# An eight-core encoder trunk: the set-up, the first front and the loads ahead of the mixers rearranged

**Profiler page.** How to read it: one execution, slowest core, us unless ns; L and a number is a source line. 1 busy time by engine, 2 the same in 40 slices (tenths; PEclk the granted TensorE clock), 3 DMA queues, 4 the chain that set the end, 5 groups by cost and what they waited for, 6 DMA issues and landing times.

```text
span 3117.3 us, 37173 instructions; the slowest of 8 cores (3095.5 to 3117.3 us)
## 1 busy us (share of the span) xinstructions
PE 2613.1 (84%) x12405; PEld 1192.5 (38%) x12405; DVE 1687.0 (54%) x2144; ACT 1179.5 (38%) x1634; POOL 236.6 (8%) x410
## 2 busy tenths in 40 slices
PE   4756758947999899988979779749999999999996
PEld 2422324523443343433434334414433444444443
DVE  4654625645577655556365646555577654244243
ACT  2232325524655523233322454516665323133121
POOL 1101100110000010000000000100000000000000
PEclk7988879968999999998999889869999999999997
DMA  6857577451322245353453764452231353334454
GB/s 205 261 174 207 174 157 153 117 128 47 69 42 60 62 72 143 62 110 59 97 124 66 194 142 110 123 127 33 60 72 33 86 116 83 63 66 81 95 104 112
DMA packets 174906, 334.43 MB, mean 107 GB/s; under 512 B 42680, under 2 KB 95744, under 8 KB 168576
## 3 DMA queue, kind: packets, MB, share of 16 engines
q0 software_dynamic: 62272, 175.93, 28.8%
q1 hardware_dynamic: 112448, 156.12, 17.2%
HBM read 373.56 MB, written 75.60 MB: 144 GB/s over the span
## 4 chain that ended last, share of the span: by engine, by line
PE 61%; DVE 13%; ACT 8%; DMA 7%; issue 6%; SPq 3%; POOLq 1%; DVEq 1%; ACTq 0%; POOL 0%
PE ps L791 14%; PE ps L805 11%; PE ps L662 10%; PE ps L668 5%; PE ps L495 4%; PE ps L680 4%; PE ps L724 2%; PE ps L587 2%; DVE arena L1181 2%; DMA yscr<-arena 1%; ACT arena L1027 1%; DVE arena L1193 1%; ACT arena L841 1%; DMA arena<-adaw 1%; DVE arena L1281 1%
## 5 line engine op out<-in xcount | busy, mean ns | idle before, releaser
L662 PE MATMUL ps<-arena 128*128 128x512 bf16 x2048 | 488.5, 381 | 19.2 <-ACT arena L991 19.2
L805 PE MATMUL ps<-arena 128*128 128x512 bf16 x2048 | 461.8, 385 | 42.0 <-DVE arena L1600 41.2
L791 PE MATMUL ps<-arena 128*128 128x512 bf16 x2048 | 447.4, 379 | 16.2 <-DVE arena L1586 16.2
L1125 ACT ACTIVATE arena<-ps 128x512 f32<-128x512 f32 x256 | 153.4, 600 | 449.8 <-PE ps L791 440.9
L1586 DVE SCALAR_TENSOR_TENSOR arena<-ps,arena 128x512 bf16<-128x512 f32 x256 | 176.9, 692 | 257.9 <-ACT arena L1125 257.5
L805 PEld LDWEIGHTS ps<-arena 128*128 128x128 bf16 x2048 | 199.5, 99 | 295.9 <-issue 68.9
L991 ACT ACTIVATE arena<-ps,arena 128x512 f32<-128x512 f32 x256 | 174.2, 689 | 357.5 <-PE ps L662 333.4
L662 PEld LDWEIGHTS ps<-arena 128*128 128x128 bf16 x2048 | 198.4, 98 | 269.7 <-issue 35.7
L791 PEld LDWEIGHTS ps<-arena 128*128 128x128 bf16 x2048 | 198.9, 97 | 260.1 <-issue 20.6
L668 PE MATMUL ps<-arena 128*128 128x512 bf16 x1024 | 264.1, 379 | 31.7 <-DVE arena L1431 28.4
L1431 DVE SCALAR_TENSOR_TENSOR arena<-arena,ps 128x512 f32<-128x512 f32 x192 | 131.5, 685 | 205.6 <-ACT arena L991 103.0
(11 more groups left out here) (214 smaller groups left out, 3303.7 us busy)
## 6 DMA issues: line engine op xcount, KB each, us to landing
arena<-adaw POOLq DMA_DIRECT2D x48, 1024.0 KB, 8.5
arena<-wff POOLq DMA_DIRECT2D x72, 512.0 KB, 6.2
arena<-wff POOLq DMA_DIRECT2D x32, 1024.0 KB, 9.7
xscr<-arena SPq DMA_DIRECT2D x16, 1024.0 KB, 18.9
arena<-angscr SPq DMA_DIRECT2D x128, 128.0 KB, 3.8
arena<-yscr SPq DMA_DIRECT2D x32, 512.0 KB, 5.9
arena<-wgate POOLq DMA_DIRECT2D x64, 256.0 KB, 3.9
arena<-xscr SPq DMA_DIRECT2D x32, 512.0 KB, 4.5
```

Source lines behind the costliest of these rows:

```text
L662: mm = pe.matmul(banks[4 + t % 2], lhsT=B.wgb[w % 3][:, kc, :], rhs=B.hT[:, kc, tt * 512:(tt + 1) * 512], start=kc == 0, stop=kc == 7)
L791: mm = pe.matmul(banks[2 + g % 3], lhsT=B.w1b[fi % 2][:, kc, fc % 4 * 128:(fc % 4 + 1) * 128], rhs=B.h2[:, kc, t2 * 512:(t2 + 1) * 512], s ...
L805: mm = pe.matmul(banks[5 + o % 2], lhsT=B.w2b[di % 3][:, fc, :], rhs=B.f1[:, fc, t2 * 512:(t2 + 1) * 512], start=fc == 0, stop=fc == 15)
L1125: act.activation(out=B.fsq[g % 2], in_=banks[2 + g % 3], func=AF.Square).then_inc(f_act.sem, f_act.mark(l, g))
```

**Timings so far.**

| what | us |
|---|---|
| device time, median of 3 runs | 3306.99 |
| lowest and highest of them | 3131.16, 3410.72 |
| profiled execution, device time | 3118.9 |
| its span (slowest core) | 3117.3 |
| spans of its 8 cores | 3095.5 to 3117.3 |
| TensorE busy | 2613.1 (84%) |
| VectorE busy | 1687.0 (54%) |
| ScalarE busy | 1179.5 (38%) |

**Computes.**

```python
cond = jax.nn.silu(c)
for l in range(DEPTH):                       # DEPTH 2, SEQ 2048, D_MODEL 1024, BATCH 8
    mod = cond @ ada_w[l] + ada_b[l]         # ada_w[l]: 1024 x 6144
    sh1, sc1, g1, sh2, sc2, g2 = [m[:, None, :] for m in jnp.split(mod, 6, axis=-1)]
    h = rmsnorm(x, norm1_g[l]) * (1.0 + sc1) + sh1
    z = h @ w_in[l]
    zp, zs, zr, zg, zm = jnp.split(z, SPLITS, axis=-1)
    ya = pool_mixer(zp, ...)
    yb = ssm_mixer(zs, ...)                  # a complex diagonal state space model in both directions
    yc = rglru_mixer(zr, zg, ...)
    yd = gmlp_mixer(zm, ...)
    ys = jnp.stack([ya, yb, yc, yd], axis=2)
    proj = jnp.einsum('blkw,kwd->blkd', ys, w_branch[l])
    gates = jax.nn.sigmoid(h @ w_gate[l] + b_gate[l]).reshape(Bsz, L, N_BRANCH, D_MODEL)
    x = x + g1 * (jnp.einsum('blkd,blkd->bld', gates, proj) @ w_out[l])
    h2 = rmsnorm(x, norm2_g[l]) * (1.0 + sc2) + sh2
    x = x + g2 * (jnp.square(jax.nn.relu(h2 @ w_ff1[l])) @ w_ff2[l])
return rmsnorm(x, final_g)
```

**Patch.**

- Modulation: the rows go alternately to two PSUM banks (6 and 4) and through three SBUF rows. ScalarE copies them out, where VectorE did. The small matmuls of a row come two pieces later instead of one.
- Set-up: ScalarE copies both halves of the transposed x, where VectorE took one. The loads of x are issued by GpSimd, where SyncE did. The two parameter calculations of VectorE come first, and those of ScalarE for layer 0 are spread over three pieces.
- Prep: a quarter has 12 steps where it had 13. In a table step VectorE does all the arithmetic and ScalarE only the sine; ScalarE made one pass more before. 20 steps stand in the set-up, 28 in the front. The 15 small stores of a quarter (`k_d`) are spread over the four table steps.
- GpSimd has no wait at the join behind the set-up, and issues three modulation loads of layer 1 ahead of it. The weights `adaw`, and the parts of `w_in` that it loads, lie in DRAM so that a partition reads one contiguous run; the slices were strided.
- Front of layer 0: the projection of a tile comes after the third of its six modulation pieces, on two banks; it came behind the sixth, on three.
- Ahead of the join behind the front: SyncE issues the first loads of the mixer stage there (`sp_first`, `sp_units`), and GpSimd issues the loads of `wgm` and `wpo` before the last waits on prep.

```diff
             pv=dram_in(f"pv{l}", [PVROWS, 128]),
-            adaw=dram_in(f"adaw{l}", [D, 6 * D]),
-            win=dram_in(f"win{l}", [D, 3072]),
+            adaw=dram_in(f"adaw{l}", [24, 128, 2048]),
+            wpo=dram_in(f"wpo{l}", [128, 8 * 512]),
...
@@ -429,16 +429,19 @@
 
         def steps_at(n):
 
-            return range(4 * max(0, n - 3) // 3, 4 * max(0, n - 2) // 3) if n < 24 else range(n + 4, n + 5)
+            return range(6 * max(0, n - 7) // 5, 6 * max(0, n - 6) // 5) if n < 24 else range(20 + 7 * (n - 24) // 6, 20 + 7 * (n - 23) // 6)
 
         out_bank = (1, 6, 7)
+        def zs_bank(l, i):
+            return banks[2 + i % (2 if l == 0 else 3)]
 
         def prep_at(o):
 
...
@@ -486,20 +489,20 @@
             mm.then_inc(r_sum.sem, r_sum.mark(l, which, tt))
 
         def pe_mod(P, l, n):
+
             nb = 5 if l == 0 else 3
+            if n >= 2:
+                P.wait_ge(mod_ev, l, n - 2)
             if n < 24:
                 P.wait_ge(aq_in[n % nb], l, n)
-                if n > 0:
-                    P.wait_ge(mod_ev, l, n - 1)
                 for kc in range(8):
-                    mm = P.e.matmul(banks[6][0:1, 0:256], lhsT=B.cond[:, kc:kc + 1], rhs=B.awq[n % nb][:, kc, :], start=kc == 0, stop=kc == 7)
+                    mm = P.e.matmul(banks[6 - n % 2 * 2][0:1, 0:256], lhsT=B.cond[:, kc:kc + 1], rhs=B.awq[n % nb][:, kc, :], start=kc == 0, stop=kc == 7)
                 mm.then_inc(mod_mm.sem, mod_mm.mark(l, n))
-            if n > 0:
-                P.wait_ge(mod_ev, l, n - 1)
+            if n >= 2:
                 for c in range(2):
-                    k = (n - 1) * 2 + c
-                    mm = P.e.matmul(banks[5][:, k:k + 1], lhsT=B.mrow[(n - 1) % 2][0:1, c * 128:(c + 1) * 128], rhs=B.onec[0:1, 0:1], start=True, stop=True)
-                mm.then_inc(mod_tr.sem, mod_tr.mark(l, n - 1))
+                    k = (n - 2) * 2 + c
+                    mm = P.e.matmul(banks[5][:, k:k + 1], lhsT=B.mrow[(n - 2) % 3][0:1, c * 128:(c + 1) * 128], rhs=B.onec[0:1, 0:1], start=True, stop=True)
+                mm.then_inc(mod_tr.sem, mod_tr.mark(l, n - 2))
 
 
         def pe_prep(P, l, q, s):
...
+                    if i >= b:
+                        P.wait_ge(p_act if (i - b) % 2 == 0 else p_dve, l, "zs", i - b)
                     for kc in range(8):
-                        mm = pe.matmul(banks[2 + i % 3], lhsT=B.wss[:, kc, j * 128:(j + 1) * 128], rhs=B.hT[:, kc, tt * 512:(tt + 1) * 512], start=kc == 0, stop=kc == 7)
+                        mm = pe.matmul(zs_bank(l, i), lhsT=B.wss[:, kc, j * 128:(j + 1) * 128], rhs=B.hT[:, kc, tt * 512:(tt + 1) * 512], start=kc == 0, stop=kc == 7)
                     mm.then_inc(p_mm.sem, p_mm.mark(l, "zs", i))
-            mods = range(25) if l + 1 < DEPTH else []
+            mods = range(24) if l + 1 < DEPTH else []
             pe_rms(P, l, 0, 0, B.s_rms)
             for tt in range(4):
                 if tt < 3:
                     pe_rms(P, l, 0, tt + 1, B.s_rms)
                 for n in mods[tt * 6:tt * 6 + 6]:
                     pe_mod(P, l + 1, n)
-                    for s in steps_at(24 + n):
-                        pe_prep(P, 0, s // 13, s % 13)
-                zs_tile(tt)
-            for n in mods[24:]:
+                    for m in range(n - 1 if n % 3 > 0 else n, n if n % 3 < 2 else n + 1):
+                        for s in steps_at(24 + m):
+                            pe_prep(P, 0, s // 12, s % 12)
+                    if n % 6 == 2:
+                        zs_tile(tt)
+                if l + 1 == DEPTH:
+                    zs_tile(tt)
+            for n in (24, 25) if l + 1 < DEPTH else []:
                 pe_mod(P, l + 1, n)
 
         def pe_mix(P, l):
...
+            for i in range(26):
                 pe_mod(P, 0, i)
                 if i < 16:
                     P.wait_ge(x_in[i % 3], i)
                     for cg in range(2):
-                        bank = banks[(0, 2, 3, 4)[(i * 2 + cg) % 4]]
-                        if i >= 2:
-                            P.wait_ge(x_cp_dve if cg == 0 else x_cp_act, i - 2)
+                        bank = banks[(0, 2, 3)[(i * 2 + cg) % 3]]
+                        if i * 2 + cg >= 3:
+                            P.wait_ge(x_cp, (i * 2 + cg - 3) // 2, (i * 2 + cg - 3) % 2)
                         else:
                             P.wait_ge(pcol_ok, 1)
                         for c4 in range(4):
                             c = cg * 4 + c4
                             tr = pe.transpose(out=bank[:, c4 * 128:(c4 + 1) * 128], in_=B.xtok[i % 3][:, c * 128:(c + 1) * 128], identity=B.ident)
                         tr.then_inc(x_tr.sem, x_tr.mark(i, cg))
-                for s in steps_at(i) if i < 24 else []:
-                    pe_prep(P, 0, s // 13, s % 13)
+                for s in steps_at(i - 1) if i < 25 else []:
+                    pe_prep(P, 0, s // 12, s % 12)
             join(P, "pe", "setup")
             for l in range(DEPTH):
                 pe_front(P, l)
...
 
+        def act_mod(P, l, n):
+            P.wait_ge(mod_mm, l, n)
+            if n >= 3:
+                P.wait_ge(mod_tr, l, n - 3)
+            P.e.activation(out=B.mrow[n % 3][0:1, :], in_=banks[6 - n % 2 * 2][0:1, 0:256], func=AF.Copy).then_inc(mod_ev.sem, mod_ev.mark(l, n))
...
                 act_rms_h(P, l, 0, tt, B.s_rms, B.hT, full)
-                if tt > 0:
+                if l + 1 == DEPTH and tt > 0:
                     zs_out_(tt - 1)
                 if tt + 1 < 4:
                     act_rms_rt(P, l, 0, tt + 1, B.s_rms)
                 for n in range(tt * 6, tt * 6 + 6) if l + 1 < DEPTH else []:
+                    act_mod(P, l + 1, n)
                     for s in steps_at(24 + n):
-                        act_prep(P, 0, s // 13, s % 13)
-            zs_out_(3)
-
-
-        def act_params(P, l):
+                        act_prep(P, 0, s // 12, s % 12)
+                    if n % 6 == 2:
+                        zs_out_(tt)
+            if l + 1 == DEPTH:
+                zs_out_(3)
+
+
+        def act_params(P, l, part):
             act = P.e
             dt = B.par[0]
             la, xx, ta, mg = B.pw
-            P.wait_ge(sc_in, l)
-            act.activation(out=dt, in_=B.ssc[:, 2], func=AF.Exp).then_inc(a_act.sem, a_act.mark(l, "dt"))
-            P.wait_ge(a_dve, l, "la")
-            act.activation(out=mg, in_=la, func=AF.Exp).then_inc(a_act.sem, a_act.mark(l, "mg"))
-            P.wait_ge(a_act, l, "mg")
...
-            if 8 <= s < 12:
-                u = 4 * q + s - 8
-                P.wait_ge(a_tx, l, u)
-                if u % 4 > 0:
-                    P.wait_ge(a_sin, l, u - 1)
-                act.activation(out=B.tv[1], in_=B.tv[0], func=AF.Identity, bias=B.magicc[:, 0:1]).then_inc(a_ta.sem, a_ta.mark(l, u))
+                act.activation(out=B.angs[u % 2], in_=B.tv[u % 2], func=AF.Sin, scale=B.turnsc[:, u % 2:u % 2 + 1]).then_inc(a_sin.sem, a_sin.mark(l, u))
 
         def act_mix(P, l):
             act = P.e
...
+                act_params(P, 1, part)
             for n in range(24):
-                if n == 2:
-                    act_params(P, 0)
-                if n < 16:
-                    P.wait_ge(x_tr, n, 1)
-                    act.activation(out=B.xT[:, 4:8, n * 128:(n + 1) * 128], in_=banks[(0, 2, 3, 4)[(n * 2 + 1) % 4]].rearrange("p (c t) -> p c t", c=4), func=AF.Copy).then_inc(x_cp_act.sem, x_cp_act.mark(n))
+                if 1 <= n < 4:
+                    act_params(P, 0, n - 1)
+                act_mod(P, 0, n)
+                for cg in range(2) if n < 16 else []:
+                    P.wait_ge(x_tr, n, cg)
+                    act.activation(out=B.xT[:, cg * 4:cg * 4 + 4, n * 128:(n + 1) * 128], in_=banks[(0, 2, 3)[(n * 2 + cg) % 3]].rearrange("p (c t) -> p c t", c=4), func=AF.Copy).then_inc(x_cp.sem, x_cp.mark(n, cg))
                 for s in steps_at(n):
-                    act_prep(P, 0, s // 13, s % 13)
+                    act_prep(P, 0, s // 12, s % 12)
             join(P, "act", "setup")
             full = lambda tt: slice(tt * 512, (tt + 1) * 512)
...
@@ -1193,12 +1210,6 @@
                 dve.scalar_tensor_tensor(out=R.tmp[c % 2], in0=B.xT[:, c, sl], scalar=B.modA[l][:, a:a + 1], in1=R.rt, op0=ALU.mult, op1=ALU.mult).then_inc(
                     r_xn.sem, r_xn.mark(l, which, tt, c))
 
-        def dve_mod(P, l, n):
-            P.wait_ge(mod_mm, l, n)
-            if n >= 2:
-                P.wait_ge(mod_tr, l, n - 2)
-            P.e.tensor_copy(out=B.mrow[n % 2][0:1, :], in_=banks[6][0:1, 0:256]).then_inc(mod_ev.sem, mod_ev.mark(l, n))
...
-                u = 4 * q + s - 9
-                P.wait_ge(a_ta, l, u)
-                dve.scalar_tensor_tensor(out=B.tv[1], in0=B.tv[1], scalar=MAGIC, in1=B.tv[0], op0=ALU.subtract, op1=ALU.subtract).then_inc(a_fr.sem, a_fr.mark(l, u))
-            if 8 <= s < 12:
+            else:
                 u = 4 * q + s - 8
```

(146 more changed lines are left out.)

70 lines of the change are left out of this document (36 added, 34 removed).

**Predicted.** No engine is full in the first 511 us; waits at joins, loads and row copies bound it. Five terms (28, 55, 30, 15, 10) sum to 138 us, 120 taken: 3118.9 to 3000 us, range 2930 to 3190 us.

**Effect.** The edit saved 1.4% of the run time.

| | before | changed |
|---|---|---|
| device time, us, median of 4 runs | 3219.07 | 3087.9 |
| lowest and highest | 3130.31, 3410.72 | 3079.98, 3406.56 |
| profiled execution, device time | 3118.9 | 3090.47 |
| its span (slowest core) | 3117.3 | 3088.9 |

The ratio of the changed kernel to the kernel before is 0.9855, with a 95% interval of 0.9815 to 0.9895. It is made from runs in which no die was slowed; the medians of the table also hold runs with a slowed die, so their quotient says less. The kernel is faster by 1.5%, some 45 us, where 119 us were forecast. A change of under 2% was given a chance of 0.10.

What follows compares the result with a forecast made beforehand.

Steps and rivals of the forecast that it cites:

- the two entries to the mixers: Layers 0 and 1, up to the mixers' matmuls: first loads issued ahead of the join give 55 and 30 us back.
- the entry of layer 0: From GpSimd's drain in the join to the mixers' matmuls at 511 us: about 30 us replace 87, so 55 back.
- that of layer 1: Last projection copy to the mixers' matmul, 52 us: the projection's DRAM round trip keeps some 20 us, so 30 back.
- its sum of 138: All five terms of the forecast together, 138 us; 120 of it taken, since some will collide with other transfers.
- The stand of 39 us behind the set-up: TensorE almost still at the join behind the set-up: three weight pieces fetched ahead, GpSimd not waiting, 28 of 39 us back.
- The set-up: Set-up of 211 us: no ping-pong between TensorE and VectorE's row copy, 8 steps fewer, partly transfer-bound, so 15 us back.
- The front: Rest of layer 0's front: norm chain hidden behind modulation pieces, but more prep work on VectorE, so 10 us back.
- four steps more: Front: four more steps and ScalarE's pass on VectorE, already busy 107 of 175 us; counted within the 10 us back.
- The strongest way to the other side: Row copies behind store-waiting sines stop TensorE, GpSimd's drain stays long: 16 steps at 12 us add 190, 3190 us; no chance given.

**Why the prediction was wrong in size and right in direction.**

**Main cause of the outcome.** The whole gain, 38 us on the traces, is made before the mixers of layer 0. What TensorE stopped waiting for there is loads: as means over the cores 20.8 us for x and 23.9 us for the modulation weights in the kernel before, 0 and 4.9 us in the changed one. The loads of x went from SyncE to GpSimd, and the weights lie in contiguous runs, are issued ahead of other loads, and in part ahead of a join. No run put the x loads, the layout or the order back alone, so how the gain splits among them is not shown. What is shown is that the gain needs the modulation rows on ScalarE. With these rows alone put back to VectorE, one bank and two SBUF rows, the ratio to the kernel before was 1.0026 (0.9995 to 1.0057) against 0.9855 (0.9815 to 0.9895), and the end came 51 us later. TensorE's wait for the row copy was 83.5 us in that kernel, 24.0 us in the kernel before and 18.3 us in the changed one: the rest of the change puts VectorE's parameter calculations ahead of all copies, for one wait of 33 us, and gives it more work in the front (134 us of 219, where it had 116 of 214). So the rows are a condition of the gain; against the kernel before they saved some 6 us of waiting by themselves.

**The step that failed: the two entries to the mixers.** The forecast took 55 us for the entry of layer 0 and 30 us for that of layer 1, 85 of its sum of 138, for issuing the first loads of the mixers ahead of the join. With both entries put back as they were, the end came 5 us later (ratio 0.9878, 0.9819 to 0.9937, against 0.9855; their intervals overlap). The reading of the chain of waits was wrong. It took the time until one late line of the chain, at 511 us and 1884 us, for the time until TensorE starts. In fact TensorE stood until 457.5 us only, and had 42.5 us of work in the 54 us behind that; in layer 1 it stood 4.1 us at the join, where 52 us were read. That work is filling matmuls, which need none of SyncE's loads that the chain names. A chain of waits shows the path of what ended last, and an engine next to it may be busy all that time.

**What the early loads did instead.** Against the kernel before, SyncE issued the first unit's eight loads ahead of the join, and TensorE's wait at the join of layer 1 grew from 4.1 to 10.4 us. The mixers behind it got 6.0 us shorter, the stretch ahead of them 8.2 us longer. In layer 0 the mixers got 8.9 us shorter, and the stretch from the set-up's end to them 2.4 us longer. With GpSimd's drain put ahead of its loads and these eight loads behind the join again, TensorE started 11.8 us earlier in layer 0 than with the drain moved alone, and waited 10.8 us for those loads a little later; the end did not move. It is one and the same wait, moved.

**GpSimd's drain.** For layer 0 the forecast expected some 30 us in place of the 87 us from the begin of this drain, in the join, to the late line of the chain. The drain stayed, 25.4 us after 32.6 us, and the 87 us became 69.6. With the drain put ahead of GpSimd's loads TensorE's wait was not ended by it any longer; the mixers began 6.1 us earlier, since SyncE was the next to end the join, and the end came 9 us earlier (ratio 0.9812, 0.9776 to 0.9849; its interval overlaps with that of the changed kernel). The drain lasts until GpSimd's own loads have landed, which these lines of the changed kernel's transfers at 395 to 430 us show beside it (issuing queue, KB each, median us from issue to landing):

```profile
arena<-pm POOLq DMA_DIRECT2D x1, 640.0 KB, 18.1
arena<-gws POOLq DMA_DIRECT2D x1, 128.0 KB, 24.1
arena<-gbs POOLq DMA_DIRECT2D x1, 1.0 KB, 24.1
```

The last load, of 1 KB, was issued at 399.5 us and landed 24.1 us later; the drain lasted from some 399.5 to 424.9 us. The Trainium skill, page "DMA: Bandwidth & Descriptors", section "Anatomy of one DMA — SWDGE (gpsimd) path", gives 2.0 us plus the bytes at 436 GB/s for one such transfer, which would make the 640 KB some 3.5 us as an estimate. The trace doesn't agree: it has 18.1 us, in a stretch in which the DMA engines were fully busy with SyncE's transfers too (DMA share 1.00 at 400 to 410 us). The measurement decides.

**The stand of 39 us behind the set-up.** The forecast laid it to the join that GpSimd waited at, and took 28 us back from issuing three weight pieces ahead of it. With GpSimd made to wait at that join again, and nothing else changed, the mixers began 12.9 us later and the end came 9.9 us later, but the stand did not come back: TensorE waited 2.3 us for the weights there, where it had waited 23.0 us in the kernel before, and was busy for 22.4 of 39 us, where it had been for 7.6. So the stand did vanish as forecast, but for the most part not by what the forecast named. The pieces landed after 22.9 us where they had taken 41.9 us, by their layout or by the order of issue. What the join costs instead is a wait of 6.6 us for the weights of the projection, and a store that a sine waits for took 31.0 us there (202 to 233 us) where it took 20.3 us in the changed kernel.

**The set-up.** Forecast as 15 us from rows that no longer go back and forth between TensorE and VectorE and from eight steps fewer, it got 40 us shorter. This term was too small. Eight steps are 19 us of it, for with eight of them in the set-up again it ended 18.9 us later, and the front paid for them. The other 21 us are not split by runs; the transposes' wait of 20.8 us for x went away, which the forecast does not name. The forecast had the set-up partly bound by transfers, at 204 GB/s; it now runs at 245 GB/s.

**The front.** Forecast as 10 us back. Together with the stand removed, the stretch from the set-up's end to the mixers of layer 0 stayed where it was: 241.2 and 243.6 us. What took the gain up is the prep steps moved into it. With 28 of the 48 steps in the set-up again, and 20 in the front where the changed kernel has 28, the set-up ended 19 us later, the mixers began 17 us earlier, and the end came 20 us earlier, on the profiled executions. What was announced as four steps more on an engine "already busy" was in fact the chain that ends the front.

**The strongest way to the other side.** It was that sines waiting for stores would stop the rows. It did happen, in small: ScalarE waited 34.1 us for stores in the front and TensorE 46.3 us for ScalarE's squares and copies there. The chain of waits lays 16.4 of these, and 12.5 us of waiting for a row copy in the set-up, to a sine held by a store. For the rest that was not tried.

**The sum.** From the runs, rows about 51, early weights 10, entries 5, and the steps moved about -20: 46 us, against 45 measured by the ratio (1.45% of 3118.9). That these add up so well is luck. Each was measured with the others in place, the 51 us hold waits that the kernel before did not have, and 5 to 10 us at the end are hardly beyond what one execution differs from the next. The stretch between the GLU of layer 0 and the front of layer 1 also got 5.6 us longer, in every variant by 3 to 7 us. VectorE has one more pass per table there; that it is the cause was not tried.

**What to carry to other kernels.**

Before a chain of waits is turned into a gain, look at the busy time of the engine that is to gain, in that very stretch, and at its first instruction behind the join, not at the first instruction that the chain names. Work issued ahead of a join delays everyone else at the join; it is only worth it when the others wait for its result first. When a stage loses its stall, ask which second chain ends it, and don't feed that chain: here eight steps moved into the front cost 20 us at the end.

When one part of a change is put back alone, the loss is what that part is worth among the others, and not what it gave to the kernel before. Compare the same wait in all three kernels before you name a cause: the wait for the row copy was 24.0, 18.3 and 83.5 us here. And when a stall is laid to a join, put the join back and look whether the stall returns, not only whether the kernel gets slower.

**What the runs showed of the hardware.**

GpSimd's drain behind freshly issued loads lasted until the last of them had landed: 25.4 us, for loads that landed within 24.1 us, the smallest of 1 KB. SyncE's issue of one load cost 0.3 to 0.6 us as a rule, but up to 5.6 us where many transfers were under way (DMA share 0.96 at 404 to 426 us of the kernel with the early drain). With the DMA engines fully busy in both, three loads of 1 MB on GpSimd's queue landed after 22.9 us in contiguous runs and issued first, and after 41.9 us in strided slices and issued behind another 1 MB; in these 39 us GpSimd's queue moved 5.13 MB and 2.90 MB, and all queues together 288 and 284 GB/s. While TensorE stood for 38 us its granted clock was 0.50, its level of 1.2 GHz.
